# Six gate chunks as seven half-size products each

## The edit

The chunks of the first 256 gate columns of `r_a` and `r_b` stay as they are. Each of the other six (`SEVEN`) is computed by a seven-product scheme: weights, `h` and result are each cut into 2 x 2 quarters, and seven products of half size (4 k-tiles, 128 columns, 256 positions) replace eight. Four sums of weight quarters are made per chunk (`sum_quarters`, VectorE), four sums of quarters of `hT` once (`fold` on VectorE, one of them on GpSimd), and the results are added up per chunk (`combine`, VectorE, with one copy on ScalarE). ScalarE splits the products' weights (`split_high`), GpSimd makes the low part of five of the seven and VectorE that of two; of the eight row tiles of `w_out` GpSimd and VectorE make four low parts each, where VectorE made all eight. The branch steps are placed between pairs of chunks, the split weights go through eight slots of half size, six operations ahead of TensorE, and the gates' tanh is taken in SBUF and not from PSUM. Sums of `hT` and of the weights are new float32 tensors in SBUF.

```diff
-for j in range(ND // 2):
-    CHUNKS += [("ra", C_RA + 256 * j), ("rb", C_RB + 256 * j), ("y", 256 * j)]
+CHUNKS += [("ra", C_RA), ("rb", C_RB)]
 NS = 2 * len(CHUNKS)
-OUT_AT = len(CHUNKS) - 3
-LOADS = [("w", c) for c in range(OUT_AT)] + [("out", 0), ("out", 1)] + \
-        [("w", c) for c in range(OUT_AT, len(CHUNKS))] + [("out", 2), ("out", 3)]
+SEVEN = [(b, c) for c in range(1, ND // 2) for b in range(2)]
+NSEV = len(SEVEN)
+PARTS = [("y", 0), ("r", 0), ("r", 1), ("y", 1), ("r", 2), ("r", 3), ("y", 2), ("r", 4), ("r", 5), ("y", 3)]
+OPS = []
+for kind, c in PARTS:
+    if kind == "r":
+        OPS += [("r", c, p) for p in range(7)]
+    else:
+        OPS += [("y", 2 * c + j, half) for j in range(2) for half in range(2)]
+OP_OF = {op: o for o, op in enumerate(OPS)}
+R_DONE = OP_OF[("r", NSEV - 1, 6)] + 1
+NSLOT = 8
+AHEAD = 6
+LOADS = [("w", c) for c in range(len(CHUNKS))]
+for at, part in enumerate(PARTS):
+    LOADS += [("out", 0)] if part == ("r", 4) else []
+    LOADS += [part]
+LOADS += [("out", c) for c in (1, 2, 3)]
...
+VLOWS = [item for item in SPLITS if item[0] == "wo" and item[1] % 2 or item[0] == "r" and item[2] in (0, 4)]
...
+        PRODUCT_BANKS = [0, 1, PVB, MB]
+        FOLDED = {1: 1, 2: 2, 3: 0, 6: 3}
+        SUM_AT = {3: 1, 1: 2, 2: 3, 5: 4}
...
+        def op_source(op):
+            kind, c, p = op
+            if kind == "r":
+                return (quarter(c, 0, 0), sums[:, 1, :, :], quarter(c, 0, 1), sums[:, 0, :, :], quarter(c, 1, 0),
+                        sum_last[:, :, :], quarter(c, 1, 1))[p]
+            t = raw[:, LOAD_OF[("y", c // 2)] % NRAW, 0:6 * 256].rearrange("p (k c) -> p k c", k=6)
+            return t[:, 3 * p:3 * p + 3, P * (c % 2):P * (c % 2) + P]
+        def slot_of(t, o):
+            kt = 4 if OPS[o][0] == "r" else 3
+            at = 4 * P * (o % NSLOT)
+            return t[:, at:at + kt * P].rearrange("p (k c) -> p k c", k=kt)
+        def slot_free_wait(eng, o):
+            if o < NSLOT:
+                eng.wait_ge(projected, NS - 3 + o // 2)
+            else:
+                eng.wait_ge(consumed, o - NSLOT + 1)
...
+            def product(o):
+                _, q, p = OPS[o]
+                out = product_out(q, p)
+                split_wait(OPS[o])
+                g = 7 * q + p
+                if g == 0:
+                    proj_taken_wait(pe, NS - 2)
+                elif g == 1:
+                    proj_taken_wait(pe, NS - 1)
+                elif g == 2:
+                    pe.wait_ge(values_taken, NH)
+                elif g == 3:
+                    pe.wait_ge(misc_taken, len(MISC))
+                    pe.wait_ge(turn_taken[2], third_begun[0])
+                else:
+                    pe.wait_ge(taken[(g - 4) % 7], (g - 4) // 7 + 1)
+                if p in FOLDED:
+                    n = FOLDED[p]
+                    if q == 0:
+                        pe.wait_ge(folded_hi[n], 1)
+                        pe.wait_ge(folded_lo[n], 1)
+                    hh, hl = (folded[:, n, e, :, :] for e in range(2))
+                else:
+                    hh, hl = (h_quarter(t, *{0: (0, 0), 4: (0, 1), 5: (1, 1)}[p]) for t in (hT_hi, hT_lo))
+                wh, wl = slot_of(w_hi, o), slot_of(w_lo, o)
+                for k in range(4):
+                    pe.matmul(out, wh[:, k, :], hh[:, k, :], start=(k == 0), stop=False)
+                    pe.matmul(out, wh[:, k, :], hl[:, k, :], start=False, stop=False)
+                    last = pe.matmul(out, wl[:, k, :], hh[:, k, :], start=False, stop=(k == 3))
+                last.then_inc(consumed, 1)
...
+            def take_product(o):
+                _, q, p = OPS[o]
+                if p == 0:
+                    act.wait_ge(consumed, o + 1)
+                    if q:
+                        act.wait_ge(c11_ready, q)
+                    nc.scalar.copy(first_copy[:, :], product_out(q, 0)).then_inc(first_copied, 1)
+                elif p == 6:
+                    squash(q, 0)
...
+            def sum_quarters(q, part):
+                one, two, last = sums[:, 0, :, :], sums[:, 1, :, :], sum_last[:, :, :]
+                if part == 0:
+                    s, count = raw_waits(("r", q))
+                    dve.wait_ge(s, count)
+                    if q:
+                        lows_wait(dve, split_count(("r", q - 1, 3)))
+                    else:
+                        dve.wait_ge(folded_lo[0], 1)
+                    nc.vector.tensor_tensor(one, quarter(q, 0, 1), quarter(q, 0, 0), ALU.subtract).then_inc(sum_ready, 1)
+                    dve.wait_ge(sum_ready, 4 * q + 1)
+                    nc.vector.tensor_tensor(two, quarter(q, 1, 1), one, ALU.subtract).then_inc(sum_ready, 1)
+                else:
+                    if q:
+                        lows_wait(dve, split_count(("r", q - 1, 5)))
+                    third = quarter(q, 0, 1)
+                    nc.vector.tensor_tensor(third, quarter(q, 1, 1), third, ALU.subtract).then_inc(sum_ready, 1)
+                    dve.wait_ge(sum_ready, 4 * q + 2)
+                    nc.vector.tensor_tensor(last, quarter(q, 1, 0), two, ALU.subtract).then_inc(sum_ready, 1)
+            def fold(n):
+                hi = [h_quarter(hT_hi, i, j).bitcast(F32) for i in range(2) for j in range(2)]
+                lo = [h_quarter(hT_lo, i, j).bitcast(F32) for i in range(2) for j in range(2)]
+                full = [folded_sum(m) for m in range(4)]
+                add = nc.vector.tensor_tensor
+                if n == 0:
+                    dve.wait_ge(scored, _s)
+                    add(full[0], hi[2], hi[3], ALU.add).then_inc(folded_full[0], 1)
+                    dve.wait_ge(folded_full[0], 1)
+                    add(full[0], full[0], lo[2], ALU.add).then_inc(folded_full[0], 1)
+                    dve.wait_ge(folded_full[0], 2)
+                    add(full[0], full[0], lo[3], ALU.add).then_inc(folded_full[0], 1)
+                elif n == 1:
+                    dve.wait_ge(folded_full[0], 3)
+                    add(full[1], full[0], hi[0], ALU.subtract).then_inc(folded_full[1], 1)
+                    dve.wait_ge(folded_full[1], 1)
+                    add(full[1], full[1], lo[0], ALU.subtract).then_inc(folded_full[1], 1)
+                else:
+                    dve.wait_ge(dil_gated, 2)
+                    dve.wait_ge(folded_full[1], 2)
+                    add(full[3], hi[1], full[1], ALU.subtract).then_inc(folded_full[3], 1)
+                    dve.wait_ge(folded_full[3], 1)
+                    add(full[3], full[3], lo[1], ALU.add).then_inc(folded_full[3], 1)
...
+            def combine(o):
+                _, q, p = OPS[o]
+                b, c = SEVEN[q]
+                left, right = gate(b, c, 0), gate(b, c, 1)
+                add = nc.vector.tensor_tensor
+                src = product_out(q, p)
+                if p:
+                    dve.wait_ge(consumed, o + 1)
+                if p == 1:
+                    dve.wait_ge(first_copied, q + 1)
+                    if q:
+                        dve.wait_ge(c12_ready, q)
+                    add(u_two[:, :], first_copy[:, :], src, ALU.add).then_inc(u_two_ready, 1)
+                elif p == 2:
+                    dve.wait_ge(u_two_ready, q + 1)
+                    add(u_three[:, :], u_two[:, :], src, ALU.add).then_inc(u_three_ready, 1)
+                elif p == 3:
+                    if q == 0:
+                        dve.wait_ge(gated_lo, 6)
+                        dve.wait_ge(valued, NH)
+                    dve.wait_ge(u_three_ready, q + 1)
+                    add(right[:, 256:512], u_three[:, :], src, ALU.add).then_inc(c22_ready, 1)
+                    add(right[:, 0:256], u_two[:, :], src, ALU.add).then_inc(u_four_ready, 1)
+                elif p == 4:
+                    add(left[:, 0:256], first_copy[:, :], src, ALU.add).then_inc(c11_ready, 1)
+                elif p == 5:
+                    add(left[:, 256:512], u_three[:, :], src, ALU.add).then_inc(c21_ready, 1)
+                elif p == 6:
+                    dve.wait_ge(u_four_ready, q + 1)
+                    add(right[:, 0:256], right[:, 0:256], src, ALU.add).then_inc(c12_ready, 1)
...
+            for o in range(len(OPS) + 2):
+                if o and o - 1 < len(OPS) and OPS[o - 1][0] == "r":
+                    combine(o - 1)
+                if o == 0:
+                    fold_low(3)
+                if o > 2 and OPS[o - 3][0] == "y" and OPS[o - 3][2] == 1:
+                    merged_low(OPS[o - 3][1])
+                if o and o - 1 < len(OPS) and OPS[o - 1][0] == "y" and OPS[o - 1][2] == 1:
+                    merge(OPS[o - 1][1])
+                for q in range(1, NSEV):
+                    for part in range(2):
+                        if o == OP_OF[("r", q, 0)] - AHEAD - 1 + part:
+                            sum_quarters(q, part)
+                for item in VLOWS:
+                    if max(DUE[item] + 1, 0) == o:
+                        vector_low(item)
```

(191 more changed lines are left out.)

185 lines of the change are left out of this document (114 added, 71 removed).

## The computation

```python
proj = einsum('bsd,dc->bsc', rmsnorm(x, norm_g), w_in)
a_qkv, z_a, b_qkv, z_b, r_a, r_b = split(proj, offs)
y_a = einsum('bsc,cd->bsd', attn_a * silu(z_a), w_pa)      # 256 -> 1024
y_b = einsum('bsc,cd->bsd', attn_b * silu(z_b), w_pb)      # 512 -> 1024
merged = sigmoid(r_a + b_merge[:D]) * y_a + sigmoid(r_b + b_merge[D:]) * y_b
out = rmsnorm(x + einsum('bsd,de->bse', merged, w_out), final_g)
```

## Baseline

| | |
|---|---|
| median of three runs | 444.41 us |
| the profiled execution, its own time | 443.48 us |
| its span in the trace | 441.7 us |
| TensorE (PE) busy | 431.6 us, 98%, 2,377 matmuls |
| VectorE (DVE) busy | 212.8 us, 48% |
| ScalarE (ACT) busy | 198.5 us, 45% |
| GpSimd (POOL) busy | 176.3 us, 40% |
| chain of waits, share of TensorE | 96% |
| granted TensorE clock, mean | 0.998 |
| DMA, mean over the span | 109 GB/s |

### Profiler output for the unedited kernel

One profiled execution on the slowest core, in us unless ns is written; L12 is line 12 of the kernel. 1 busy time (PEld: TensorE's weight loads), 2 busy tenths in 40 slices (PEclk: granted clock), 3 DMA queues, 4 the chain that ended last, 5 costly groups with the idle time before them and its releaser, 6 DMA issues.

```text
span 441.7 us, 6258 instructions
## 1 busy us (share of the span) xinstructions
PE 431.6 (98%) x2377; PEld 374.5 (85%) x2377; DVE 212.8 (48%) x367; ACT 198.5 (45%) x401; POOL 176.3 (40%) x113
## 2 busy tenths in 40 slices
PE   7899999999999999999999999999999999999995
PEld 6789998899889988988888888888888888888885
DVE  3831244344435446757857664827025173083334
ACT  5743555335544464567555554533223543332111
POOL 4744442243243333646499543534355354200000
PEclk9999999999999999999999999999999999999999
DMA  8962234622452263024122022222222284210421
GB/s 284 286 192 96 96 96 83 159 96 95 91 150 97 96 168 110 25 96 143 49 95 96 0 73 96 96 72 96 95 71 96 95 261 156 113 66 0 149 90 47
DMA packets 40044, 48.31 MB, mean 109 GB/s; under 512 B 3768, under 2 KB 35536, under 8 KB 40016
## 3 DMA queue, kind: packets, MB, share of 16 engines
q1 hardware_dynamic: 37568, 47.72, 34.4%
q10 hardware_dynamic: 2448, 0.21, 0.4%
HBM read 39.48 MB, written 2.15 MB: 94 GB/s over the span
## 4 chain that ended last, share of the span: by engine, by line
PE 96%; DMA 2%; DVE 1%; ACT 1%; SPq 0%; issue 0%; DVEq 0%; ACTq 0%
PE ps L766 20%; PE ps L770 20%; PE ps L767 20%; PE ps L816 4%; PE ps L818 4%; PE ps L817 4%; PE ps L890 3%; PE ps L974 3%; PE ps L975 3%; PE ps L973 3%; PE ps L873 3%; PE ps L917 3%; PE ps L907 2%; DMA xs<-in_x 2%; PE ps L865 1%; PE ps L850 0%
## 5 line engine op out<-in xcount | busy, mean ns | idle before, releaser
L662 POOL TENSOR_TENSOR w_lo<-raw,w_hi 128x1024 fp32r<-128x1024 f32 (+1 forms) x59 | 138.1, 2342 | 175.4 <-ACT w_hi L990 175.4
L766 PE MATMUL ps<-hT_hi,w_hi 128*128 128x512 f32 x336 | 135.0, 402 | 1.1 <-DVE hT_lo L1241 1.1
L770 PE MATMUL ps<-hT_lo,w_hi 128*128 128x512 f32 x336 | 131.2, 390 | 0.0
L767 PE MATMUL ps<-hT_hi,w_lo 128*128 128x512 f32 x336 | 131.1, 390 | 0.0
L770 PEld LDWEIGHTS ps<-hT_lo,w_hi 128*128 128x128 f32 x336 | 63.1, 188 | 13.5
L766 PEld LDWEIGHTS ps<-hT_hi,w_hi 128*128 128x128 f32 x336 | 63.2, 188 | 11.2 <-issue 1.3
L767 PEld LDWEIGHTS ps<-hT_hi,w_lo 128*128 128x128 f32 x336 | 63.3, 188 | 9.9
L990 ACT CAST w_hi<-raw 128x1024 fp32r<-128x1024 f32 (+1 forms) x58 | 59.2, 1020 | 8.3 <-PE ps L770 5.4
L816 PE MATMUL ps<-w_hi,hT_hi 128*128 128x256 f32 x160 | 45.6, 285 | 0.0
L818 PE MATMUL ps<-w_lo,hT_hi 128*128 128x256 f32 x160 | 44.7, 279 | 0.0
L817 PE MATMUL ps<-w_hi,hT_lo 128*128 128x256 f32 x160 | 44.6, 279 | 0.0
(11 more groups left out here) (148 smaller groups left out, 665.6 us busy)
## 6 DMA issues: line engine op xcount, KB each, us to landing
raw<-in_w_in SPq DMA_DIRECT2D x25, 1024.0 KB, 4.9
KTs<-KTs SPq DMA_DIRECT2D x20, 256.0 KB, 3.4
raw<-in_w_out SPq DMA_DIRECT2D x4, 1024.0 KB, 4.8
xs<-in_x SPq DMA_DIRECT2D x4, 512.0 KB, 5.3
raw<-in_w_pb SPq DMA_DIRECT2D x4, 512.0 KB, 4.1
res<-in_x SPq DMA_DIRECT2D x4, 512.0 KB, 3.9
out<-weighted SPq DMA_DIRECT2D x8, 256.0 KB, 2.1
raw<-in_w_in SPq DMA_DIRECT2D x2, 512.0 KB, 8.9
```

Of the source, the lines that this page charges most:

```text
L662: nc.gpsimd.tensor_tensor(ring(w_lo, n, kt), src, ring(w_hi, n, kt).bitcast(F32), ALU.subtract).then_inc(lo_ready, 1)
L766: pe.matmul(out, wh, hh, start=(k == 0), stop=False)
L767: pe.matmul(out, wl, hh, start=False, stop=False)
L770: return pe.matmul(out, wh, hl, start=False, stop=(k == kts - 1))
```

## Timing with the edit

New time over old: 1.041, so slower.

The kernel took 462.59 us (median of four runs, 460.24 to 463.78) against 444.05 us before: 1.041 times as long, 95% interval 1.037 to 1.046. The profiled execution after took 460.24 us and was the fastest of the four; its span is 458.2 us, 16.5 us more than before.

The account below looks back on a forecast made before the run. The prediction took TensorE to bound the kernel where the change acts: 6.0 us off its matmuls, less 1 to 3 us of waits and small gaps, net about 4 us from 444.4 us, giving 440.4 us, range 437.8 to 446.5 us.

Parts of the forecast that it names:

- The matmul saving of 6.0 us: Six gate chunks on TensorE: 288 matmuls of 512 columns, 65.1 us, become 504 of 256 columns, 59.1 us.
- The small gaps that were expected at the product starts: TensorE in the changed gate chunks: small gaps at the 42 short product starts, given no size of their own.
- VectorE's 7.4 to 11.4 us per chunk: VectorE's added work per gate chunk: 2.8 + (2.8 to 6.8) + 1.8 us, near its limit beside TensorE's 9.9 us.
- the estimated 0.4 us for an addition of 256 columns: VectorE's seven additions of 256 columns per gate chunk, estimated at 0.4 us each, 2.8 us together.
- the sums (3.9 us within 2.8 to 6.8): VectorE's four sums of 512 columns per gate chunk: 0.69 us each with GpSimd idle, 1.71 us otherwise.
- The 1.8 us for the two low parts: VectorE's two low parts per gate chunk, entered as 1.8 us in its time for the chunk.
- I expect 1 to 3 us of TensorE waits there.: TensorE waits of 1 to 3 us at the folding of h, the first products and around the refilled weight buffers.
- a deadline: Folding of h, ten VectorE instructions of 1,024 columns: to end within five steps of 5.4 us, beside the gating.
- The way to a slower time: VectorE needs 11.4 us per chunk; TensorE waits 1.5 us in six chunks, 3 us at first products: 450.4 us; slower 0.18.

## Afterwards

### Why the prediction was wrong

**The main cause of the slower time.** The forecast was 440.4 us; the kernel took 462.59 us, against 444.05 us before. The seven-product scheme puts elementwise work on VectorE and GpSimd at once, and VectorE's instructions with two SBUF inputs stand still while a GpSimd instruction runs. VectorE so needs more time than TensorE leaves it, TensorE waits for PSUM banks and weights that VectorE frees or makes, and after two of these waits it ran at the lower clock for a while. The number: with VectorE's work whole and only GpSimd's low parts of the product and branch weights and its folding additions cut to 8 columns, the kernel took 443.88 us, against 443.76 us before the change in the same session, and VectorE's same 451 instructions took 251.7 in place of 276.6 us. (A low part is the second of the two operands that each weight is split into.) Taking the folding additions and the sums of weight quarters away and leaving GpSimd's low parts at full size gave 443.49 us. So VectorE's work fits without GpSimd's, and GpSimd's low parts fit beside less VectorE work; the two together cost some 19 us. Cutting GpSimd's low parts also makes them ready sooner; that share was not separated, but none of TensorE's new waits was ended by GpSimd.

**What bounds the kernel.** The prediction said TensorE, at full clock, and that held for the kernel before, where it makes up 96% of the chain of waits (the work that ended last, followed back). In the kernel after it is 76%, with 12% VectorE, and the clock was not full throughout.

**The matmul saving of 6.0 us.** It came from 504 matmuls of 256 columns at 0.117 us in place of 288 of 512 columns. The sign was right, the size too high. In the products the distance between starts was 0.120 us and not the 0.117 us of the value steps that the prediction read it from, which takes back 1.4 us; the stretch between the attention and the output, without its waits, comes to 114.9 us against 119.7 us, a saving of 4.8 us. Why the distance differs stays open. The small gaps that were expected at the product starts were not there: with GpSimd's work cut, 60 matmuls over five product starts took 7.20 us, 0.120 us each.

**VectorE's 7.4 to 11.4 us per chunk.** Measured: 9.8 us, against TensorE's 10.1 us. The range held, and so did the estimated 0.4 us for an addition of 256 columns (0.42 us) and the sums (3.9 us within 2.8 to 6.8). The 1.8 us for the two low parts had no measured row behind it; they took 3.0 us. For the chunks in the middle it was also right that this leaves nearly no wait: between 330 and 380 us TensorE lost 0.9 us.

**"I expect 1 to 3 us of TensorE waits there."** This is the step that failed. The waits cost 17.2 us from start to start (15.8 us as the profile lists them) and the slower matmuls behind them 4.3 us more, 21.5 us in all, of which 16.2 us fell before 330 us, from the folding to the first products. The folding of `h` was counted as ten instructions, given a deadline and never priced. Its seven additions took 15.1 us (2.2, 3.3, 3.3, 1.2, 1.2, 2.0 and 1.9 us), where undisturbed they take about 8.5 us. In that stretch VectorE also had the gating, and it was busy for 55.0 of 60 us. The first three additions stood ahead of the z gate operation that TensorE waited 5.5 us for. Moving those three behind the gate took that wait away and brought two others of 3.6 and 3.8 us; the time stayed at 461.53 us. Cut to 8 columns in their old places, all seven together gave back only 5.9 us (456.69 us), because five of them still waited for GpSimd. So the place of the first three was not what cost the time; the stretch held too much VectorE work beside GpSimd's.

**The way to a slower time.** The prediction named it rightly, VectorE at its limit, but priced it at 12 us and 450.4 us, and put it in the wrong place. It had 1.5 us of wait in each of the six chunks, under the condition that VectorE needs 11.4 us for a chunk, and it needed 9.8 us. It had 3 us for the first products, where the stretch from 272 to 330 us alone held 11.2 us of listed waits (5.5, 2.6, 1.7, 0.7 and 0.7 us), and nothing for the clock. At the lower of the two levels (1.2 GHz, a matmul of 512 columns every 0.43 us; mean granted clock 0.93, 0.79 and 0.86 in three stretches of 12 us) TensorE took 2.6 us longer after the 5.5 us wait and 1.2 us longer after the 2.6 us wait.

The Trainium skill, "SBUF — State Buffer", section "SBUF: two separate sides", says that VectorE, in an instruction with two SBUF inputs, and GpSimd, in one that reads SBUF, take turns on one shared pair of ports, and that it is "an exclusive lock, not a bandwidth split". The traces agree: an addition of 8 columns that began just behind a GpSimd instruction lasted 2.32 us, until that one ended, where one alone took 0.16 us. The prediction had this hold for the sums of a chunk, whose upper bound it took from a stretch with GpSimd at work, but hardly for the two low parts (0.9 us each, where they took 1.5 us) and not for the folding, where it made 15.1 us of about 8.5 us.

### What to carry to other kernels

Replacing matmuls by elementwise sums is paid on VectorE and GpSimd, and in this kernel they did not work as two engines for it: price each new instruction with two SBUF inputs at its own time plus the wait for GpSimd's running one, and add it up over the stretch, not as a mean over the phase. Work that is done once, as the folding here, needs a price of its own, as it falls into one short stretch. An engine at its limit there can't work off a late start, so add up its queue from the first new instruction on, and compare with TensorE's time at each hand-over. If such a block looks misplaced, move it once to see whether the wait vanishes or only moves.

### What the runs showed of the hardware

A VectorE addition of 8 columns took 2.3 us beside GpSimd and 0.16 us alone. Cutting three such additions from 1,024 columns to 8 took off their own 1.0 us each and left the wait for GpSimd's instruction. In the other direction GpSimd's low part of 1,024 columns went from 2.40 to 3.36 us. VectorE instructions with one operand in PSUM were not stretched: the additions of product results took 0.41 to 0.42 us, and the gate operations 0.67 to 0.69 us, in the kernel after and with GpSimd's work cut.

After the 5.5 us wait the next 13 matmuls of 512 columns took 5.6 us, most of them 0.43 us apart, before TensorE was back at full clock. After a 2.6 us wait at the first products twelve matmuls of 256 columns came 0.21 us apart. After the 2.2 and 1.7 us waits at 386 and 389 us they came 0.12 us apart at once: a wait of this length did not lower the clock each time.

Matmuls of 256 columns started 0.117 us apart in the value steps of the kernel before and 0.120 us apart in the half-size products.
